# Loading, norming and transposing x tile by tile behind the first modulation weight

### Which function is being tuned?

```python
def rms_norm(x, g):
    xf = x.astype(jnp.float32)
    y = xf * lax.rsqrt(jnp.mean(xf * xf, axis=-1, keepdims=True) + EPS)
    return (y * g.astype(jnp.float32)).astype(x.dtype)

def modulate(x, g, shift, scale):
    return rms_norm(x, g) * (1.0 + scale) + shift
...
        ada = jax.nn.silu(c) @ w_ada[layer] + b_ada[layer]
        shift1, scale1, gate1, shift2, scale2, gate2 = jnp.split(ada[:, None, :], 6, axis=-1)

        u = modulate(h, norm1_g[layer], shift1, scale1)
        proj = u @ w_in[layer]
        u_ssm, q, k, v, q_idx, k_idx, w_idx, g_ssm, g_attn = jnp.split(proj, offsets, axis=-1)
```

### What was edited?

x is loaded in four tiles of 0.5 MB: tile 0 where all of x was, tile 1 between the two halves of the ssm weight (which is now two transfers with a semaphore each), tiles 2 and 3 behind it. Square, scale and norm run for each tile by itself. The modulation is applied while a transposed tile is taken out of PSUM: for tile 0 by ScalarE in both halves, for the others by ScalarE in one half and by VectorE in the other. TensorE transposes tile 0 where all tiles were, and the others between the products of the projection. The first phases of the mixer on VectorE wait for the angles and no longer for the b tables; two scratch places moved for that. Left out below: declarations of semaphores and the counts of later norms.

```diff
@@ -153,8 +153,10 @@
     def indexer(i):
         return [("idx", i, h) for h in range(NH - 2)] + [("uc", i)] + [("idx", i, h) for h in range(NH - 2, NH)]
 
-    o = [("lam", 0)] + [("uT", t, n) for t in range(TT) for n in range(2)] + [("mod", 0)]
-    o += [("ssm", t) for t in range(TT)] + [("cT", j) for j in range(4)]
+    o = [("lam", 0), ("uT", 0, 0), ("uT", 0, 1), ("mod", 0)]
+    for t in range(1, TT):
+        o += [("uT", t, 0), ("uT", t, 1), ("ssm", t - 1)]
+    o += [("ssm", TT - 1)] + [("cT", j) for j in range(4)]
     o += [("kkT", 0), ("vwT", 0), ("vw", 0), ("qiT", 0), ("qiT", 1)] + s5_build(0)
     o += [("qiT", 2), ("uc", 0), ("qiT", 3)] + s5_apply(0)
     for i in range(1, TT):
@@ -189,7 +191,7 @@
 ORDER = {g: n for n, g in enumerate(groups_in_order())}
 TAKEN_OUT = {}
 for _g in ORDER:
-    _v = _g[0] in BY_VECTOR or _g in (("sh", 2), ("sh", 3))
+    _v = _g[0] in BY_VECTOR or _g in (("sh", 2), ("sh", 3)) or (_g[0] == "uT" and _g[1] > 0 and _g[2] == 1)
     TAKEN_OUT[_g] = (_v, 1 + sum(1 for v, _ in TAKEN_OUT.values() if v == _v))
 AT = {n: g for g, n in ORDER.items()}
 
...
@@ -465,6 +468,9 @@
 
         @block.sync
         def _(sp):
+            def x_rows(t):
+                sp.dma_start(H[:, t, :], a["x"][0, P * t:P * (t + 1), :]).then_inc(x_tile[t], 16)
+
             def load(g):
                 n = ITEMS[g]
                 earlier = [h for h, m in ITEMS.items() if m < n and STREAM_SLOT[m] == STREAM_SLOT[n]]
@@ -474,8 +480,14 @@
                 if k == "A":
                     part, j = g[1] // 4, g[1] % 4
                     sp.dma_start(a3(slot, 2), wada_k[:, 2 * j:2 * j + 2, 2048 * part:2048 * (part + 1)]).then_inc(s, 16)
-                elif k in ("ssm", "qi", "q", "gs", "ga"):
-                    c0 = {"ssm": O_SSM, "qi": O_QI, "q": O_Q, "gs": O_GS, "ga": O_GA}[k] + 512 * g[1]
+                elif k == "ssm":
+                    for half, to in enumerate((S["ssm_in"], s)):
+                        ks = slice(KD // 2 * half, KD // 2 * (half + 1))
+                        sp.dma_start(a3(slot, 8)[:, ks], win_k[:, ks, O_SSM:O_SSM + 512]).then_inc(to, 16)
+                        if half == 0:
+                            x_rows(1)
+                elif k in ("qi", "q", "gs", "ga"):
+                    c0 = {"qi": O_QI, "q": O_Q, "gs": O_GS, "ga": O_GA}[k] + 512 * g[1]
                     sp.dma_start(a3(slot, 8), win_k[:, :, c0:c0 + 512]).then_inc(s, 16)
                 elif k == "misc":
                     v = a3(slot[:, 0:8 * 200], 8)
@@ -522,7 +534,7 @@
 
             sp.dma_start(c_in, a["c"][0].rearrange("(p k) -> p k", k=KD)).then_inc(S["c_in"], 16)
 
-            sp.dma_start(H[:], a["x"][0].rearrange("(t p) d -> p t d", p=P)).then_inc(S["x_in"], 16)
+            x_rows(0)
 
             def bias_of_part(part):
                 for q in range(4):
@@ -535,6 +547,8 @@
             bias_of_part(0)
             for g in list(ITEMS)[2:]:
                 if g == ("misc", 0):
+                    x_rows(2)
+                    x_rows(3)
                     state_tables()
                 if g == ("gs", 0):
 
@@ -720,8 +734,8 @@
             tt(fi, aim1, lr)
             tt(t1, nr, li)
             tt(fi, fi, t1, ALU.subtract)
-            link(E.memset(D0[:, 0:32], -1.0))
-            tt(den, den, D0[:, 0:32], ALU.pow)
+            link(E.memset(nr, -1.0))
+            tt(den, den, nr, ALU.pow)
             tt(fr, fr, den)
             tt(fi, fi, den)
 
@@ -926,10 +940,11 @@
             act.wait_ge(S["dt_in"], 16)
             A(dtb, dtb, ACT.Exp).then_inc(S["dt_exp"], 1)
             takes(A(lam, done(act, ("lam", 0))[:, 0:64], ACT.Copy), ("lam", 0))
-            act.wait_ge(S["x_in"], 16)
-            for t in range(TT):
-                link(A(UB[:, DM:2 * DM], H[:, t, :], ACT.Square, accum_out=ssq[:, t:t + 1]))
-            A(junk1, ssq[:, 3:4], ACT.Copy).then_inc(S["squares"], 1)
+
+            def squared(t):
+                act.wait_ge(x_tile[t], 16)
+                link(A(ut4[:, t], H[:, t, :], ACT.Square, accum_out=ssq[:, t:t + 1]))
+                A(junk1, ssq[:, t:t + 1], ACT.Copy).then_inc(S["squares"], 1)
 
             def root(c, count):
                 act.wait_ge(S["inverse"], count)
@@ -941,13 +956,23 @@
                 src = b[:, 0:width] if view is None else view(b)
                 takes(A(dst, src, func), g)
 
-            root(slice(0, TT), 1)
-            act.wait_ge(S["rstd_ok"], 1)
-            for t in range(TT):
+            def normed(t):
+                squared(t)
+                root(slice(t, t + 1), t + 1)
+                act.wait_ge(S["rstd_ok"], t + 1)
                 A(ut4[:, t], H[:, t], ACT.Copy, scale=rstd[:, t:t + 1]).then_inc(S["u_tile"], 1)
-            for t in range(TT):
-                for n in range(2):
-                    out_copy(("uT", t, n), uT[:, 4 * n:4 * n + 4, P * t:P * (t + 1)], view=lambda b: a3(b[:, :], 4))
+
+            def modulated(t):
+                for n in range(2 if t == 0 else 1):
+                    b = done(act, ("uT", t, n))
+                    for k in range(4):
+                        d = 4 * n + k
+                        ins = A(uT[:, d, P * t:P * (t + 1)], b[:, P * k:P * (k + 1)], ACT.Identity, scale=scT[:, d:d + 1], bias=shT[:, d:d + 1])
+                        if t == 0 and k < 3:
+                            ins.then_inc(S["u_ok_s"], 1)
+                    takes(ins, ("uT", t, n))
+
+            normed(0)
             act.wait_ge(S["angles"], 1)
             A(E9, E9, ACT.Exp)
             A(AimS, AimS, ACT.Sin)
@@ -1005,11 +1030,15 @@
                     A(b[:, 0:w], b[:, 0:w], ACT.Relu).then_inc(S["relu_done"], 1)
 
             act.wait_ge(S["modulation"], 1)
-            taken(act, ("uT", TT - 1, 1))
-            for k in range(1, KD, 2):
-                A(uT[:, k], uT[:, k], ACT.Identity, scale=scT[:, k:k + 1], bias=shT[:, k:k + 1]).then_inc(S["u_ok_s"], 1)
+            modulated(0)
+            normed(1)
+            modulated(1)
+            normed(2)
+            normed(3)
             for t in range(TT):
                 out_copy(("ssm", t), unat[:, t, :])
+                if t < 2:
+                    modulated(t + 2)
                 taken(act, ("ssm", t))
                 act.dma_start(UD[P * t:P * (t + 1), :], unat[:, t, :]).then_inc(S["u_rows"], 16)
             b = done(act, ("kkT", 0))
...
@@ -1169,9 +1198,19 @@
                 link(V.tensor_scalar(newt[:, c], newt[:, c], -0.5, 1.5, ALU.mult, ALU.add))
                 link(V.tensor_tensor(rstd[:, c], rstd[:, c], newt[:, c], ALU.mult))
 
-            dve.wait_ge(S["squares"], 1)
-            rms_scale(slice(0, TT), 1)
-            V.tensor_copy(junk1, rstd[:, 0:1]).then_inc(S["rstd_ok"], 1)
+            def normed(t):
+                dve.wait_ge(S["squares"], t + 1)
+                rms_scale(slice(t, t + 1), t + 1)
+                V.tensor_copy(junkp, rstd[:, t:t + 1]).then_inc(S["rstd_ok"], 1)
+
+            def modulated(t):
+                b = done(dve, ("uT", t, 1))
+                for k in range(KD // 2, KD):
+                    ins = V.tensor_scalar(uT[:, k, P * t:P * (t + 1)], b[:, P * (k - 4):P * (k - 3)], scT[:, k:k + 1], shT[:, k:k + 1],
+                                          ALU.mult, ALU.add)
+                takes(ins, ("uT", t, 1))
+
+            normed(0)
             ada_row(0)
 
             dve.wait_ge(S["g1_in"], 16)
@@ -1179,10 +1218,10 @@
             b4 = b[:, :].rearrange("p (c q r) -> p q r c", c=4, q=4)[:, :, 0]
             V.tensor_copy(a3(shT, 2), b4[:, 0:2])
             out(V.scalar_tensor_tensor(a3(scT, 2), b4[:, 2:4], 1.0, a3(g1T, 2), ALU.add, ALU.mult), ("mod", 0))
-            V.tensor_copy(junk1, scT[:, 0:1]).then_inc(S["modulation"], 1)
-            taken(dve, ("uT", TT - 1, 1))
-            for k in range(0, KD, 2):
-                V.tensor_scalar(uT[:, k], uT[:, k], scT[:, k:k + 1], shT[:, k:k + 1], ALU.mult, ALU.add).then_inc(S["u_ok_v"], 1)
+            V.tensor_copy(junkp, scT[:, 0:1]).then_inc(S["modulation"], 1)
+            for t in range(1, TT):
+                normed(t)
+                modulated(t)
 
             def s5_kernel(q):
 
@@ -1217,7 +1256,7 @@
 
             def s5_phases(q):
 
-                dve.wait_ge(S["b_ok"], 1)
+                dve.wait_ge(S["angles"], 1)
                 if q == 1:
                     dve.wait_ge(S["u_tile"], TT)
                 COS, SIN = COSb[q], SINb[q]
...
@@ -1778,9 +1817,12 @@
 
             ada_piece(0)
             ada_piece(1)
-            for t in range(TT):
+
+            def turn_u(t):
                 pe.wait_ge(S["u_tile"], t + 1)
                 transposed_rows("uT", t, ut4)
+
+            turn_u(0)
             ada_piece(2)
             ada_piece(3)
             pe.wait_ge(S["ada_row"], 1)
@@ -1788,14 +1830,33 @@
             for c in range(4):
                 ins = tr(b[:, P * c:P * (c + 1)], ada_rows[0][:, P * c:P * (c + 1)])
             end(ins)
-            w = a3(arrived(pe, ("ssm", 0)), 8)
```

(48 more changed lines are left out.)

### What does the profiler show before the change?

The page is one execution under the profiler, slowest core; times in us unless marked ns, Lnnn a source line. Parts: engine busy times, 40 slices in busy tenths (PEclk is TensorE's granted clock), DMA queues, the critical chain, the costliest instruction groups (busy, mean ns, idle before and its releaser), DMA issues.

```text
span 1197.0 us, 14788 instructions
## 1 busy us (share of the span) xinstructions
PE 1124.3 (94%) x5570; PEld 494.5 (41%) x5571; DVE 526.0 (44%) x1143; ACT 180.7 (15%) x385; POOL 235.5 (20%) x256
## 2 busy tenths in 40 slices
PE   4899899989999999999899999999999999997997
PEld 2344555434333444444333443444444344333332
DVE  0296666986933202437532333333332233332236
ACT  5212322232213000121000000000000000000001
POOL 6767393100000000020011111111111111111100
PEclk9899888999999999999999999999999899999999
DMA  9860441451341522025999999999999999999887
GB/s 341 214 208 18 154 131 32 159 193 54 141 133 45 175 88 71 36 80 209 380 376 420 420 412 418 416 413 419 419 420 412 391 422 401 405 408 396 327 343 309
DMA packets 87032, 323.45 MB, mean 270 GB/s; under 512 B 29400, under 2 KB 32472, under 8 KB 57264
## 3 DMA queue, kind: packets, MB, share of 16 engines
q1 hardware_dynamic: 67072, 282.93, 60.1%
q0 software_dynamic: 13488, 36.23, 7.8%
q10 hardware_dynamic: 6400, 3.33, 1.1%
HBM read 305.53 MB, written 28.33 MB: 279 GB/s over the span
## 4 chain that ended last, share of the span: by engine, by line
PE 67%; DMA 18%; DVE 10%; issue 2%; ACT 1%; SPq 1%; ACTq 0%; POOL 0%; DVEq 0%; POOLq 0%
PE ps L1677 19%; PE ps L2061 14%; PE ps L2090 6%; DMA XT<-u_rows,idx 6%; PE ps L2028 5%; PE ps L1650 5%; PE ps L1936 5%; DMA ring<-in_w_exp_up 3%; DMA ring<-in_w_exp_down 3%; PE ps L1797 3%; PE ps L2072 2%; DMA ring<-in_w_ada 2%; DMA ADA<-in_w_exp_up 2%; PE ps L1696 1%; DMA ring<-expert_rows 1%
## 5 line engine op out<-in xcount | busy, mean ns | idle before, releaser
L2061 PE MATMUL ps<-ring,XT 128*32 128x512 f32 (+1 forms) x1152 | 219.6, 608 | 9.7 <-DMA ADA<-in_w_exp_up 6.2
L1677 PE MATMUL ps<-uTs,ring 128*128 128x512 f32 (+1 forms) x416 | 185.3, 602 | 1.3 <-DVE sm L1291 1.3
L1497 DVE TENSOR_TENSOR uTs<-uTs,ps 128x256 f32<-128x256 f32 x44 | 18.5, 421 | 256.3 <-ACT uTs L1107 256.3
L1677 PEld LDWEIGHTS ps<-uTs,ring 128*128 128x128 f32 (+1 forms) x416 | 77.9, 191 | 100.5 <-issue 100.0
L844 POOL DMA_INDIRECT XT<-u_rows,idx x45 | 45.9, 1020 | 360.2 <-DVE idx L1486 333.7
L2090 PE MATMUL ps<-ring,uTs 128*32 128x512 f32 (+1 forms) x576 | 109.1, 596 | 3.4 <-DVE uTs L1501 2.3
L1545 DVE SCALAR_TENSOR_TENSOR uTs<-ps,gat,ADA 128x512 f32<-128x512 f32 x88 | 62.0, 746 | 113.3 <-PE ps L2090 78.6
L2061 PEld LDWEIGHTS ps<-ring,XT 128*32 128x32 f32 (+1 forms) x1152 | 63.0, 121 | 116.3 <-issue 113.3
L1107 ACT ACTIVATE uTs<-ps 128x256 f32<-128x256 f32 x44 | 16.9, 385 | 479.2 <-PE ps L2061 332.3
L2061 PE MATMUL ps<-ADA,XT 128*32 128x512 f32 (+1 forms) x320 | 87.6, 604 | 0.0
L2028 PE MATMUL ps<-ring,XT 128*128 128x512 f32 x192 | 84.4, 592 | 0.0
(11 more groups left out here) (355 smaller groups left out, 1387.4 us busy)
## 6 DMA issues: line engine op xcount, KB each, us to landing
ring<-in_w_exp_gate SPq DMA_DIRECT2D x52, 1024.0 KB, 14.5
ring<-in_w_exp_up SPq DMA_DIRECT2D x52, 1024.0 KB, 22.5
ring<-in_w_exp_down SPq DMA_DIRECT2D x52, 1024.0 KB, 23.4
ring<-in_w_ada SPq DMA_DIRECT2D x12, 2048.0 KB, 11.5
ring<-in_w_in SPq DMA_DIRECT2D x7, 2048.0 KB, 8.9
ADA<-in_w_exp_gate SPq DMA_DIRECT2D x12, 1024.0 KB, 15.9
ADA<-in_w_exp_up SPq DMA_DIRECT2D x12, 1024.0 KB, 22.8
ADA<-in_w_exp_down SPq DMA_DIRECT2D x12, 1024.0 KB, 24.2
```

The lines of the kernel that those rows point to most:

```text
L1677: ins = mm(b[0:rows_, 0:cols], l, r, start=(k == 0), stop=(k == len(chunks) - 1))
L2061: ins = mm(a3(ps[0][c, :], 2), xgT[par][:, k, c], wgu[r][:, k], start=(k == 0), stop=(k == KD - 1))
```

### What were the times without the change?

| | |
|---|---|
| median of 3 runs | 1199.35 us (1197.31 to 1199.91) |
| profiled execution, span | 1197.0 us |
| PE busy | 1124.3 us, 94% |
| DVE busy | 526.0 us, 44% |
| ACT busy | 180.7 us, 15% |
| POOL busy | 235.5 us, 20% |
| chain that ended last | PE 67%, DMA 18%, DVE 10% |

### What was expected?

Until the first projection, weights arriving one behind the other bound the kernel. A 6.1 us earlier start, less 2.6 for transposes and 1 of waiting, ends the projection 2.5 us earlier, kept to the end: 1196.6 us, range 1192.8 to 1201.0.

### Did it help?

Change in run time: +0.81%.

The changed kernel takes 1207.54 us (median of 6 runs, 1205.88 to 1210.29), the kernel before 1198.19 us in the runs beside them (6 runs, 1196.09 to 1199.91): a ratio of 1.0081, 95% interval 1.0067 to 1.0095. It is slower by 9.4 us by the medians, 9.7 by the ratio. The profiled execution has a span of 1204.5 us against 1197.0; the ratio, and not these two single executions, is the measure.

What follows compares the result with a forecast made beforehand.

Steps and rivals of the forecast that it cites:

- The last modulation weight lands 4.2 us earlier, with 1.5 MB less of x ahead of it: Load queue before the first projection: 1.5 MB of x's 2 MB leaves it, so that weight, there at 32.52, lands 4.2 us earlier.
- The weight in halves saves another 1.9 us, so that the start gains 6.1: Start of the first projection: its weight's first half arrives in time, removing a 1.9 us wait; start gains 6.1 us.
- 24 transposes among the products cost 2.6 us: First projection on TensorE: 24 of 32 transposes now stand among its products, costing 2.6 us, 3.5 at most.
- One microsecond of waiting in all, for tile 1 and ahead of tile 2: First projection: TensorE waits 1 us for norms, about 4.8 us on ScalarE and VectorE against six products of 5 to 8.
- The clock as the way to a slower kernel, 1206 us: Last modulation piece and a third of the projection at low clock: 1.7 and some 9 us lost; slower had chance 0.15.
- What is gained at the projection is kept to the end: After the projection (cT, kkT, vwT): TensorE work back to back, so the 2.5 us gain is kept to the end.

### Why was the prediction wrong?

The forecast was 1196.6 us (1192.8 to 1201.0), a small gain; the kernel takes 1207.54, 9.4 us more than the 1198.19 beside it. (The forecast's own terms give a gain of 2.5 us, which is 1196.85 from the 1199.35 it started at; the difference is nothing against the miss.)

**The main cause.** TensorE stops in the middle of the projection, because ScalarE has the norm of tile 3 ahead of the modulation of tile 2, and that stop is paid a second time by a lower clock. In the changed kernel TensorE waits 4.49 us for tile 2; then eight records take 6.41 us and not 3.60, at a granted clock of 0.50 (the 1.2 GHz level) that comes back to 1.00 (2.4 GHz). (The other wait in the projection, 0.77 us, has eight records at full pace behind it, 3.60 us.) So the first projection ends 6.5 us late although it starts 4.6 us early. With tile 2 modulated ahead of the norm of tile 3, the projection took 33.7 us from first product to next group, against 41.5, and the ratio to the kernel before fell from 1.0081 to 1.0055. With the wait filled with products that nothing reads, the clock stayed up and the eight records took 3.67 us; that run's ratio was 1.0057, with an interval that touches the changed kernel's. And the kernel before, delayed by such products so that the next group also started at 75.3 us, was 7.2 us slower (interval 4.9 to 9.3): the delay there is most of the loss.

**The second part.** Behind a wait of 2.20 us that both kernels have near 549 us, the clock fell in the changed kernel and not in the one before, 3.2 us. About 40 us later it is the other way round: the clock falls in the kernel before and not in the changed one, and 1.6 of the 3.2 us are back. With the wait near 549 us filled (on top of tile 2 first) the kernel took 1199.18 us, a ratio of 1.0017 (1.0004 to 1.0030), against 1.0055 (1.0036 to 1.0073) without the fill. Those two edits together take back nearly all that the change lost; what is left is not a gain. How late each profiled kernel was against the kernel before, in us:

| kernel | next group (68.80) | rows for the experts (486.29) | third gather (591.86) | fourth gather (611.16) | end (1197.0) |
|---|---|---|---|---|---|
| changed | 6.5 | 5.1 | 8.3 | 6.8 | 7.5 |
| changed, tile 2 first | 0.8 | 1.5 | 4.8 | 3.2 | 5.9 |
| changed, wait for tile 2 filled | 6.0 | 6.5 | 9.7 | 8.1 | 7.9 |
| changed, norms before the modulation | 3.6 | 2.8 | 6.0 | 4.5 | 5.1 |
| before, 8 products of delay | 6.5 | 5.2 | 5.3 | 5.3 | 7.6 |
| before, 2 products of delay | 0.9 | 1.1 | 1.1 | 1.2 | 2.9 |
| changed, tile 2 first, wait near 545 us filled | 0.3 | -1.6 | -1.5 | -1.4 | -1.3 |

**Step by step.**

- *The last modulation weight lands 4.2 us earlier, with 1.5 MB less of x ahead of it.* Right: its products start at 28.24 us and not at 32.52, 4.3.
- *The weight in halves saves another 1.9 us, so that the start gains 6.1.* Wrong: 4.6. Before, the first product came 1.96 us behind the modulation and waited for the weight; now it comes 1.56 behind it and waits for ScalarE. In all five profiles with the new front that gap was 1.56 us, the time of four modulations of 128x128: the projection's first group takes the PSUM bank of the first transposes (five banks in turn), and the program lets it begin only when all four chunks are out of it. The semaphore for each chunk suggests a start after one. I had not counted the banks. (This is read from the program and fits the 1.56 us; no run gave the group another bank.) And 4.6 is the best case: with the same front, three other profiles have the first product at 35.76 to 35.97, because the last modulation weight's products took 2.46 to 3.64 us there and 1.92 here.
- *24 transposes among the products cost 2.6 us.* Right: 0.87 us for each of three groups.
- *One microsecond of waiting in all, for tile 1 and ahead of tile 2.* This is the step that failed. For tile 1 it held: no wait there. I then took ScalarE to be as far along as TensorE, and did not write out its order for tiles 2 and 3: square, root, norm of tile 2, the same of tile 3, a copy, and only then the modulation that TensorE waits for. The waits were 0.77 and 4.49 us, 5.3 where the sum had 1, and the products themselves took 3.4 us more than before (34.0 and not 30.6), most of it behind the wait of 4.49. The norm was also dearer than its parts: one VectorE step on 128x1 took 0.16 us for tile 1 and 1.67 for tile 3, beside a GpSimd operation on 128x1024. With tile 2 modulated first, TensorE had no wait for the modulation of tile 2 or 3, and 1.45 us for the norm of tile 2.
- *The clock as the way to a slower kernel, 1206 us.* The right danger and nearly the right time, but the time is luck. I had feared it for the last modulation piece and the first third of the projection, 1.7 and 9 us; with my 2.6 of transposes and 1 of waiting those terms come to 1207.6, not to 1206. The low stretch at the start of the projection costs nothing new, for it was there before as well (granted 0.52 from 38.4 to 44.4 us). The last piece ran at full pace in the profile of the changed kernel (1.92 us); it was slow in four other profiles with the changed front (2.46 to 3.64), but also in one of three with the old one (3.38). The new low stretches lie behind the wait for tile 2 and behind the wait near 549 us. The Trainium skill, "TensorE: Matmul & The Clock Gate", section "What's actually happening", says that the throttled state is the default and that activity releases it; the filled waits agree with it, 3.67 us against 6.41.
- *What is gained at the projection is kept to the end.* As a rule about shifts it is near here: 6.5 us at 75 us were 5.1 at 486, and the plain delay of 6.5 us ended as 7.2. But it left out that later waits can turn out dearer or cheaper, as the ones near 549 and 590 us did: two products of delay, 0.9 us at 70 us, ended as 2.6.

**What stays open.** Why the clock falls behind the 2.20 us wait in one kernel and not in another. It fell in all four profiled kernels with the changed front in which that wait was left (1.5, 2.8, 5.1 and 6.5 us late at 486 us), and in none of the three with the old front (0, 1.1 and 5.2 late). The waits themselves are the same, and a lateness of 5.1 and 5.2 us gave both outcomes; so lateness alone does not decide it. Some 40 us later the same kernels part the other way: the clock stayed up in those four and fell in the other four, the one with the filled wait among them. Each of the eight profiled kernels has one of the two falls, none has both or neither. One profile of each kernel can't tell a property of the change from the moment at which the wait happened to come. The Trainium skill, "TensorE: Matmul & The Clock Gate", says in the section "What's actually happening" that the hardware's activity window runs free of the kernel and does not restart with it, which would allow chance; no run here shows it. Open too is what happens among the experts, where single profiles gain or lose up to 4 us against each other: with tile 2 first the fourth gather is 3.2 us late, and the runs are 6.6 us slower by their ratio (4.3 to 8.7).

### What carries over to other kernels?

When work is moved between the products of a matmul stage, write out the order of every helper engine for every tile, not for the first one, and put what TensorE waits for next ahead of what it needs a tile later. A stop of TensorE can cost a slow stretch on top of the wait: here 4.5 us of waiting and 2.7 more, and nothing behind a wait of 0.77. Products that nobody reads, put into the stop, tell the two apart, and an equal delay put into the old kernel tells how much of a loss is only the delay. A gain at the front that leaves TensorE with more short stops can be a loss. Follow how late the kernel is from point to point, and not at one point: a step of 3.2 us was half gone 40 us later.

### What did the runs show beyond that?

- In this program a product stage that starts on a bank still being emptied waits for the whole bank, whatever finer semaphores stand beside it: its first product came 1.56 us behind the modulation in all five profiles.
- Sixteen records of modulation products took 3.64 us at 15.76 and at 21.39 in the kernel before while the table shows a granted clock of 1.00 there, and 1.92 at 32.52. Near the start of a kernel the granted clock of the table and the pace of the records do not agree; the durations are the safer reading.
- An unchanged piece of code differs in clock from one kernel to the next: the two kernels with tile 2 first lost 5.1 and 1.7 us of full clock (the shortfall of the granted clock, summed) between 130 and 150 us. The run of the kernel before with two extra products spread from 1192.46 to 1203.75 us. Differences of 2 us need many runs here.
